# Gate and up products of an FFN in seven block products of sums in place of eight

**Profile.** The page is one execution under the profiler, slowest core; times in us unless marked ns, Lnnn a source line. Parts: engine busy times, 40 slices in busy tenths (PEclk is TensorE's granted clock), DMA queues, the critical chain, the costliest instruction groups (busy, mean ns, idle before and its releaser), DMA issues.

```text
span 3174.5 us, 51614 instructions
## 1 busy us (share of the span) xinstructions
PE 3091.1 (97%) x20426; PEld 2890.9 (91%) x20426; DVE 1573.0 (50%) x3331; ACT 871.7 (27%) x2230; POOL 202.8 (6%) x271
## 2 busy tenths in 40 slices
PE   9999999689999999999999999999999999999999
PEld 7877878669999999999899998888889999999999
DVE  6574737557444454448131322366766454444454
ACT  6343436643111111114222121433444111111110
POOL 0000001012000000003000000011112000000000
PEclk9999999989999999999999999999999999999999
DMA  6222256567111111111313232567661111111111
GB/s 232 92 91 101 74 182 194 159 255 275 61 40 40 40 57 49 53 40 41 116 59 128 83 101 96 181 218 227 207 219 54 40 53 53 53 40 40 40 40 53
DMA packets 152985, 331.18 MB, mean 104 GB/s; under 512 B 18736, under 2 KB 72144, under 8 KB 136904
## 3 DMA queue, kind: packets, MB, share of 16 engines
q1 hardware_dynamic: 134984, 200.20, 18.9%
q0 software_dynamic: 17856, 128.98, 11.8%
HBM read 255.16 MB, written 101.76 MB: 112 GB/s over the span
## 4 chain that ended last, share of the span: by engine, by line
PE 87%; DVE 4%; DMA 4%; SPq 2%; ACT 2%; issue 1%; DVEq 0%; ACTq 0%
PE ps L1065 64%; PE ps L1087 17%; PE ps L1205 1%; DMA ret_s<-zS 1%; DMA chunk<-g_cols 1%; PE ps L1078 1%; PE ps L1388 1%; PE ps L1166 1%; DMA cb<-acc_rows 1%; PE ps L1184 1%; SPq L508 1%; PE ps L1383 0%; ACT sc L839 0%; DVE sc L1554 0%; DVE hL L1443 0%
## 5 line engine op out<-in xcount | busy, mean ns | idle before, releaser
L1065 PE MATMUL ps<-hH,wH 128*128 128x344 f32 x2880 | 921.0, 320 | 2.8 <-issue 2.1
L1065 PE MATMUL ps<-hH,wL 128*128 128x344 f32 x2880 | 919.0, 319 | 0.0
L1065 PE MATMUL ps<-hL,wH 128*128 128x344 f32 x2880 | 918.3, 319 | 0.0
L1065 PEld LDWEIGHTS ps<-hH,wH 128*128 128x128 f32 x2880 | 541.8, 188 | 4.9 <-issue 3.5
L1065 PEld LDWEIGHTS ps<-hH,wL 128*128 128x128 f32 x2880 | 541.0, 188 | 0.0
L1065 PEld LDWEIGHTS ps<-hL,wH 128*128 128x128 f32 x2880 | 540.0, 187 | 0.7
L1437 DVE TENSOR_TENSOR wL<-raw,wH 128x2048 fp32r<-128x2048 f32 x121 | 278.7, 2303 | 337.3 <-ACT wH L740 337.1
L740 ACT ACTIVATE wH<-raw 128x2048 fp32r<-128x2048 f32 x122 | 231.2, 1910 | 745.2 <-PE ps L1065 661.0
L1065 PE MATMUL ps<-hidH,wH 128*128 128x344 f32 x1056 | 339.1, 321 | 0.0
L1065 PE MATMUL ps<-hidH,wL 128*128 128x344 f32 x1056 | 338.2, 320 | 0.0
L1065 PE MATMUL ps<-hidL,wH 128*128 128x344 f32 x1056 | 338.1, 320 | 0.0
(11 more groups left out here) (199 smaller groups left out, 3689.1 us busy)
## 6 DMA issues: line engine op xcount, KB each, us to landing
raw<-in_w POOLq DMA_DIRECT2D x122, 1024.0 KB, 5.2
qkv_rows<-ot SPq DMA_DIRECT2D x72, 256.0 KB, 2.0
zS<-in_state_in SPq DMA_DIRECT2D x32, 512.0 KB, 4.6
ret_s<-zS SPq DMA_DIRECT2D x32, 512.0 KB, 5.4
kv_s<-in_cache SPq DMA_DIRECT2D x2, 8160.0 KB
qkv<-qkv_rows SPq DMA_DIRECT2D x48, 256.0 KB, 4.1
g_cols<-rw SPq DMA_DIRECT2D x48, 172.0 KB, 2.8
v_rows<-rw SPq DMA_DIRECT2D x32, 256.0 KB, 2.1
```

The lines of the kernel that those rows point to most:

```text
L1065: mm = pe.matmul(out, lhs[k][a], rhs[k][b], start=(k == 0 and q == 0), stop=(k == n - 1 and q == 2))
```

**Starting point.**

- time, median of 3 runs: 3178.45 us (3177.24 to 3179.78)
- span of the profiled execution (its own time is not recorded apart from this): 3174.5 us
- TensorE matmul busy: 3091.1 us, 97%
- VectorE busy: 1573.0 us, 50%
- ScalarE busy: 871.7 us, 27%
- GpSimd busy: 202.8 us, 6%
- mean granted TensorE clock: 0.991 of full
- share of the chain that ended last: TensorE, VectorE, DMA: 87%, 4%, 4%

**Reference program.**

```python
def swiglu(h, w_gate, w_up, w_down):
    return (jax.nn.silu(h @ w_gate) * (h @ w_up)) @ w_down

# per layer i
xp = xp + yp            # yp: attention (layer 0) or retention (layer 1)
xp = xp + swiglu(rmsnorm(xp, ffn_norm[i]), f_w_gate[i], f_w_up[i], f_w_down[i])
# the sample tokens xs likewise, with the same weights
```

**Patch.** Tokens are worked in two halves of 512 columns (first, h=1) and 520 (second, h=0), each in two groups of 256 or 260. All 33 FFN weight units are loaded and cut again for the second half. For one turn of 256 hidden columns, gate is a 2 x 2 block product: (two hidden blocks) x (two halves of the model columns) x (two token groups), computed with seven block products of 12 matmuls, in Winograd's form of Strassen's scheme; up likewise. The sums of weight blocks are made by GpSimd, the sums of activation blocks by VectorE and GpSimd, once for each half. Activations are therefore scaled by the norm's factor before the products. Banks 0 to 3 of PSUM take the products, 4 to 7 the down products; a turn's down products run one turn later, token group 0 between gate and up, group 1 after up.

```diff
+R_ORDER = (2, 1, 0)
+HALF0, HALF_W = (0, NS + 512), (NS + 252, 256)
+W_OP = (0, 4, 3, 5, 1, 6, 2)
+P_BANK = (0, 1, 2, 1, 0, 3, 2)
+P_FRESH = (True, True, True, False, False, True, False)
...
 # GpSimd
+            def combinations(u, r0, n0, i):
+                wf = w_ops_f[u]
+                b11, b21, b22, b12 = (raw[:, u, b * BW:(b + 1) * BW] for b in range(4))
+                pool.tensor_tensor(wf[:, 3, 1, :], b12, b11, ALU.subtract).then_inc(f_comb, 1)
+                pool.tensor_tensor(wf[:, 5, 1, :], b22, b12, ALU.subtract).then_inc(f_comb, 1)
+                pool.tensor_tensor(wf[:, 4, 1, :], b22, wf[:, 3, 1, :], ALU.subtract).then_inc(f_comb, 1)
+                pool.tensor_tensor(wf[:, 6, 1, :], b21, wf[:, 4, 1, :], ALU.subtract).then_inc(f_comb, 1)
...
 # ScalarE
+            def ffn_turn(h, r0, n0, i, first=False, final=False, between=None, behind=None):
+                if not first:
+                    act.wait_ge(f_down, at(DOWNS, 0, i, n0))
+                    hidden_hi(h, n0 - 1, i, 1, 1, 1)
+                    hidden_hi(h, n0 - 1, i, 2, 0, 1)
+                    cut_down(2, r0 - 1, i)
+                snapshot(h, n0, i, 0)
+                cut_plain(1, r0, i)
+                cut_combined(1, n0, i)
+                for x in range(4):
+                    gate_silu(h, n0, i, x)
...
+                if not final:
+                    cut_plain(0, r0 + 1, i)
+                    cut_combined(0, n0 + 1, i)
+                if not first:
+                    snapshot(h, n0, i, 1)
+                if behind:
+                    behind()
+                hidden_hi(h, n0, i, 0, 0, 0)
+                hidden_hi(h, n0, i, 3, 1, 0)
...
 # TensorE
+            def product(h, n0, i, u, q, a_base=None, j0=0):
...
+                for kc in range(KH):
+                    for n, (a, b) in enumerate(((0, 0), (0, 1), (1, 0))):
+                        mm = pe.matmul(out, wv[:, W_OP[q], a, kc * P:(kc + 1) * P], parts[b][:, kc, :], start=(P_FRESH[q] and kc == 0 and n == 0),
+                                       stop=(kc == KH - 1 and n == 2), skip_group_check=True)
+                mm.then_inc(f_prod, 1)
...
+            def ffn_turn(h, r0, n0, i, first=False, between=None, a_base=None, j0=0):
+                products(h, r0, n0, i, 0, a_base, j0)
+                if not first:
+                    downs(h, r0 - 1, n0 - 1, i, 0, 2)
+                if between:
+                    between()
+                products(h, r0, n0, i, 1)
+                if not first:
+                    downs(h, r0 - 1, n0 - 1, i, 1, 2)
...
 # VectorE
+            def ffn_turn(h, r0, n0, i, first=False, final=False):
+                if not first:
+                    hidden_lo(h, n0 - 1, i, 3, 1, 1, 1)
+                    hidden_lo(h, n0 - 1, i, 4, 2, 0, 1)
+                middle2(h, n0, i, 0)
+                if not first:
+                    cut_down(2, r0 - 1, i)
+                middle3(h, n0, i, 0)
+                c22(h, n0, i, 0)
+                cut_plain(1, n0, i)
+                c21(h, n0, i, 0)
+                cut_combined(1, r0, i)
+                c12(h, n0, i, 0)
+                if not first:
+                    f_drains(h, n0 - 1, i, 0, range(KC))
+                if not final and not first:
+                    cut_plain(0, n0 + 1, i)
+                middle2(h, n0, i, 1)
+                if not final:
...
+                    cut_combined(0, r0 + 1, i)
+                middle3(h, n0, i, 1)
+                c22(h, n0, i, 1)
+                gated(h, n0, i, 0)
+                gated(h, n0, i, 1)
+                c21(h, n0, i, 1)
+                gated(h, n0, i, 2)
+                hidden_lo(h, n0, i, 1, 0, 0, 0)
+                c12(h, n0, i, 1)
+                gated(h, n0, i, 3)
...
+            def ffn(n, j0):
...
+                ffn_half(1, r0, n0)
+                reciprocal(n, 0, 0, rr2)
+                scaled(n, 0, 0, rr2)
+                f_drains(1, n0, FG - 1, 0, range(3))
+                reciprocal(n, 0, 1, rr2)
+                scaled(n, 0, 1, rr2)
+                f_drains(1, n0, FG - 1, 0, range(3, 6))
+                a_lo(n, 0, 0)
+                scaled(n, 0, 2, rr2)
+                f_drains(1, n0, FG - 1, 0, range(6, KC))
+                first_sum(n, 0)
+                second_sum(n, 0)
+                f_drains(1, n0, FG - 1, 1, range(3))
+                scaled(n, 0, 3, rr2)
+                fourth_sum(n, 0)
+                f_drains(1, n0, FG - 1, 1, range(3, KC))
+                for q in range(1, 7):
+                    a_lo(n, 0, q)
+                ffn_half(0, r1, n1, True)
```

More of the change, by code:

```diff
@@ L101, in drain, with group, at @@
     return i * (per // NB) + (j // NB + 2)
+def group(h, g):
+    c0 = HALF0[h] + g * HALF_W[h]
+    return slice(c0, c0 + HALF_W[h])
+def at(per, c, i, n0):
+    return i * per + (n0 * per + c)
 def residues(a):
@@ L149, in r_stored, with xr_pieces @@
     return h * (16 * r_stores_to(27, b)) + 16 * (r_stores_to(n, b) + 1)
+def xr_pieces(k):
+    return sum(4 if m == 0 else 1 for m in M_ORDER[k::3])
 def tile_columns(m):
@@ L311, in trunk @@
     drained = [sem(f"drained{b}") for b in range(NB)]
-    xr_loaded = [sem(f"xr_loaded{k}") for k in range(3)]
+    rows_loaded = [sem(f"rows_loaded{k}") for k in range(3)]
     x_loaded = [sem(f"x_loaded{t}") for t in range(TG)]
@@ L425, in load, with f_squares @@
                     .then_inc(raw_loaded[s], 16)
+            def f_squares(n, h, sq_, acc_):
+                before, wide = squares_before(stat(n, h)), 2 * HALF_W[h]
+                for k in range(1, KC):
+                    pool.wait_ge(sq_ready, before + k + 1)
+                    if k == 1:
+                        pool.tensor_tensor(acc_[:, 0:wide], sq_[:, 0, 0:wide], sq_[:, 1, 0:wide], ALU.add).then_inc(sq_used, 2)
+                    else:
+                        pool.wait_ge(sq_used, before + k)
+                        pool.tensor_tensor(acc_[:, 0:wide], acc_[:, 0:wide], sq_[:, k % 2, 0:wide], ALU.add).then_inc(sq_used, 1)
@@ L439, in _ @@
                 for tl, n in ((0, P), (1, 83)):
-                    pool.tensor_tensor(bK[0:n, k, tl, :], bK[0:n, k, tl, :], bQ[0:n, k, tl, :], ALU.mult).then_inc(b_prod, 1)
+                    pool.tensor_tensor(bK[0:n, k, tl, :], bK[0:n, k, tl, :], bQ[0:n, k, tl, :], ALU.mult).then_inc(pool_made, 1)
             load(mixing, 2)
-            square_sums(1)
+            ffn(1, J_WO, False)
             second = U_R1 // SLOTS + 1
-            with pool.Fori(mixing + 1, second) as r:
-                for s in range(SLOTS):
-                    load(r, s)
             def r1_loads(h, us):
@@ L463, in _ @@
             with pool.Fori(0, RH) as h:
-                load(h, 0, first)
-                load(h, 1, first)
+                load(h, 0, first, FG)
+                load(h, 1, first, FG)
                 for ch in range(8):
@@ L470, in _ @@
                     pool.tensor_tensor(rsq[:, 0, :], rsq[:, 0, :], rsq[:, 1, :], ALU.add).then_inc(rsq_added, 1)
[L471 to L475, removed]
+                load(h, 2, first, FG)
+            ffn(3, J_RO + (RH - 1) * RO_J, True)
         @block.sync
@@ L714, in _ @@
                 chunk_loads(h)
[L717 to L726, removed]
+            sp.wait_ge(f_drain, at(DOWNS, DOWNS, 0, TURNS + FG))
+            sp.dma_start(y[:, :, HALF0[1]:T], xT[:, :, HALF0[1]:T]).then_inc(copied, 16)
+            sp.wait_ge(f_drain, at(DOWNS, DOWNS + KC, 0, 2 * TURNS - 1))
+            sp.dma_start(y[:, :, group(0, 0)], xT[:, :, group(0, 0)]).then_inc(copied, 16)
+            for k in range(KC):
+                sp.wait_ge(f_drain, at(DOWNS, DOWNS + KC + k + 1, 0, 2 * TURNS - 1))
+                sp.dma_start(y[:, k, group(0, 1)], xT[:, k, group(0, 1)]).then_inc(copied, 16)
             sp.wait_ge(copied, 16 * (G + 4 * G + TG - 1 + KC))
@@ L923, in _, with f_squares @@
[L923 to L927, removed]
+            def f_squares(n, h, sq_, j0=None):
+                before, cols, wide = squares_before(stat(n, h)), slice(HALF0[h], HALF0[h] + 2 * HALF_W[h]), 2 * HALF_W[h]
+                for k in range(KC):
+                    if j0 is not None:
+                        act.wait_ge(drained[(j0 + KC + k) % NB], drain(j0 + KC + k))
+                    if k >= 2:
+                        act.wait_ge(sq_used, before + k)
+                    act.activation(sq_[:, k % 2, 0:wide], xT[:, k, cols], ACT.Square).then_inc(sq_ready, 1)
@@ new lines, in f_roots, with a_hi @@
+            def f_roots(n, h, rr_, banks):
+                e, width = stat(n, h), HALF_W[h]
+                act.wait_ge(sum_done, sums_before(e) + 1)
+                for g in range(2):
+                    act.activation(rr_[:, g, 0:width], ps[:, banks[g], 0:width], ACT.Sqrt, bias=epsb, scale=1.0 / D).then_inc(root_ready, 1)
+            def a_hi(n, h, q):
+                e = stat(n, h)
+                if q == 0:
+                    act.wait_ge(f_prep, PREPS * e + SCALED[0])
+                if q == 1:
```

(162 more changed lines are left out.)

521 lines of the change are left out of this document (348 added, 173 removed).

**After the run.** New time over old: 1.0224, so slower.

The changed kernel takes 3249.61 us (3247.86 to 3251.2, four runs) against 3178.44 us: a ratio of 1.0224, 95% interval 1.021 to 1.0239. It is 71 us slower. The profiled execution took 3251.07 us, its span is 3249.4 us.

What follows compares the result with a forecast made beforehand. TensorE was taken as the limit in both FFN stages. 123 us from fewer products less 10, 24, 32, 16 and 22 gave 19 us saved, raised to 28 for VectorE slipping work between waits: 3150 us, range 3105 to 3190.

Steps and rivals of the forecast that it cites:

- The gain in the turns: FFN turns: 168 matmuls at each width, 39.7 us a group for gate and up in place of 45.3; 123 us saved.
- Turns nearly full: Steady half turns: about 25 us of VectorE beside 31 us of matmuls keeps TensorE nearly fed; 10 us allowed for late sums.
- The rival that GpSimd's weight sums would make every half turn late: Half turns: VectorE late by 2 us in each of 44, 88 us, time about 3230 us; slower was given 0.16.
- The seams: Starts and ends of FFN halves: operands must be normalised and summed before products; terms of 24, 32, 16 and 22 us.
- the two entries: Start of each FFN: the 15 us of projection left cover part of the operand making; 12 us exposed, twice.
- the two changes of halves: Middle of each FFN: the last down products wait for drains queued behind the operand making; 16 us, twice.
- the second half's squares: Second turn of each FFN: these squares hold up ScalarE; 8 us, twice.
- the rest: Last down products, the hand-over to retention and first turns add 22 us.
- VectorE's chain: Before each half's products: two reciprocals, sixteen scalings, three sums and seven low parts, about 30 us of VectorE.
- the 15 us of projection: Projection work left for TensorE at each FFN entry, taken to cover part of VectorE's operand making, leaving 12 us exposed.

**Why the prediction was wrong.**

The forecast was a gain of 28 us, 3150 us within 3105 to 3190; the kernel took 3249.61 us, 71 us more than before. The main cause: at the start of each half of each FFN, VectorE makes the operands of the block products (scalings, sums, low parts, some 32 us) in one chain, at the first entry with the squares ahead of it, while TensorE has little or nothing left to do. The starts and ends of the halves cost about 180 us, where the turns between gain 109. When each half's scalings were done twice, 27 us more of VectorE work, the time rose by 30.4 us; when the second half took over the first half's operands, it fell by 80 us (9 of them from narrower groups) to 3169.6 us, just under the kernel before.

- **The gain in the turns: right, a little too large.** Said: 117 and 119 ns a matmul at 256 and 260 columns, 123 us saved. Measured: nine half turns of 264 matmuls in 281.52 us, 31.28 us each at 256 columns, 31.70 at 260, 62.98 for both against 67.95 before: 109 us. Per matmul that is 118.9 and 120.4 ns (the chain has 48 down matmuls in 5.71 us and 84 products in 9.99), 0.464 ns a column at 256 where 344 columns took 0.457: there is a small part that doesn't shrink with the width. The Trainium skill's page "TensorE: Matmul & The Clock Gate" (Wait — 56ns, not 53.3ns?) has such a fixed part, about 2.5 ns beside the columns at 2.4 GHz; by its formula 256 columns would take 109 ns, an estimate, and the trace's 118.9 ns decides. Doing one of the seven products twice cost 119.9 us, so the scheme's gain is real inside the turns.
- **Turns nearly full: right.** Said: 25 us of VectorE beside 31 us of matmuls, 10 us lost in all. Measured: 24.4 us of VectorE in 31.28, and not one gap of TensorE in four stretches of about 290 us. The rival that GpSimd's weight sums would make every half turn late did not happen.
- **The seams: the step that failed.** Said: 24 us at the two entries, 32 at the two changes of halves, 16 for the second half's squares, 22 for the rest, 94 in all. By the chain of waits the entries, up to the first down products of their second turns, took 104.7 and 115.9 us for 49 and 71.5 us of matmuls at full pace, 56 and 44 too much (40 was said for the two together, with the squares); the changes of halves took 90.3 and 91.0 us for 57.4, 33 too much each (32 was said for the two together); the hand-over to retention took about 24 us too much. That is about 190 us, of which the kernel before lost little; the spans, 75 us apart although the turns gain 109, give 184.
- **Why the entries were mis-sized.** The length of VectorE's chain was right (31.7 us from the first scaling to the last low part in the first layer, "about 30" was said). What was wrong was what it delays. First, its start: squares, roots and a weight cut put the first scaling at 720.5 us, 23 us after the attention's last matmul at 697.7 us, so that more than half of the 15 us of projection that were to cover it had run; TensorE itself stood 7.5 us there for the sum of squares. Second, what waits for its end: the first drain of gate products stands behind all seven low parts in VectorE's order, so the last four gate products, 5.9 us, run only after the chain. Third, what begins after that: GpSimd's sums for the next gate weights start when the last gate product is done, and with ScalarE's and VectorE's cuts take 12 us (758.7 to 770.5 us), in which the up products wait 4.1 us. Besides, four scalings that met GpSimd's sums took 4.7 us longer than alone. A chain of waits was priced by its longest link, with the links at its two ends left out.
- **The second half's squares: right in kind, too small.** Said: 8 us in each second turn. TensorE waited 11.7 and 11.4 us there. With one square in place of eight those waits were gone and the time fell by 32 us: 7.9 and 12.7 us in the second turns, 10 at the first entry and 1.5 at the second. For the squares at an entry the sum had no term.
- **The lower clock had no term in the sum, and what it costs stays open.** TensorE's granted clock fell to 1.2 GHz in the long gaps (0.50 of full from 739 to 745 us, 0.76 as the mean of the first entry), and behind them matmuls of 256 columns started 213 ns apart in place of 119; outside the turns TensorE was busy some 51 us longer than its matmuls there take at full pace. A part of that costs nothing: with the gaps at the entries filled by matmuls of ones the clock stood at full while VectorE made its operands (727 to 745 us), and the kernel took 3252.6 us, since VectorE decides when the next products begin. But behind the gaps that were left the clock was down there too (the last four gate products of the first turn took 8.54 us in place of 5.90), so the price of the lower clock as a whole isn't shown. At the changes of halves nothing was tried.
- **A theory of ours that fell in part.** That the wait for the root was the main part of the entries: with the norm's factor left out (in the kernel whose second half reuses operands) the time fell by only 8.4 us. At the second entry VectorE's order puts the chain behind a drain of the projection, and it began 3.5 us earlier. At the first entry it began 12.5 us earlier after the attention's end, but the weights then came late.

**What to carry to other kernels.**

A scheme that saves matmuls but needs operands summed and cut beforehand must be priced at its starts as well as in its steady turns: count the whole chain from the last input to the last operand, with what stands before it and behind it in the same engine's order, and see what TensorE has left to do meanwhile. Splitting the tokens doubles the number of such starts; here two halves in two layers, at over 30 us each, took back more than one product in eight could give. When an engine is idle before a slow-clock stretch, see who decides the next start before the clock is blamed.

**What the runs showed of the hardware that had not been expected.**

VectorE's operations on two SBUF inputs are held up for long when GpSimd works on SBUF. In the changed kernel four scalings of 256 columns took 1.66 us alone, and 6.36 us beside GpSimd's sums (VectorE, then GpSimd, at the first entry):

```profile
731.82 1.66 DVE L2053 SCALAR_TENSOR_TENSOR aF<-xT,gains,aHF 128x256 f32<-128x256 f32 x4
...
736.64 6.36 DVE L2053 SCALAR_TENSOR_TENSOR aF<-xT,gains,aHF 128x256 f32<-128x256 f32 x4
...
784.63 4.04 DVE L2146 TENSOR_TENSOR hidL<-ut,hidH 128x256 fp32r<-128x256 f32 x1 [11.79 <-ACT hidH L1119]
```

```profile
738.48 1.45 POOL L548 TENSOR_TENSOR w_up_f<-raw 128x512 f32<-128x512 f32 x1
739.88 1.44 POOL L549 TENSOR_TENSOR w_up_f<-raw 128x512 f32<-128x512 f32 x1
741.29 1.44 POOL L551 TENSOR_TENSOR w_up_f<-raw,w_up_f 128x512 f32<-128x512 f32 x1
...
784.68 1.27 POOL L548 TENSOR_TENSOR w_up_f<-raw 128x512 f32<-128x512 f32 x1
785.91 1.26 POOL L549 TENSOR_TENSOR w_up_f<-raw 128x512 f32<-128x512 f32 x1
787.13 1.25 POOL L551 TENSOR_TENSOR w_up_f<-raw,w_up_f 128x512 f32<-128x512 f32 x1
```

The Trainium skill's page "SBUF — State Buffer" (Who interferes with whom) says that a VectorE instruction with two SBUF inputs contends with a GpSimd instruction that reads SBUF, and its section Summary: rules for kernel authors that the second to issue blocks until the first is done. The scalings agree: the last three took about 1.48 us each, one GpSimd operation. VectorE's drains, with one of their inputs in PSUM, took 0.41 to 0.43 us beside such operations in a steady turn (851 to 855 us). The last VectorE row took 4.04 us in place of 0.42, three GpSimd operations in a row and not one. The slowed scalings make VectorE's chain some 4.7 us longer at each entry. And a float32 matmul of ones appears in the trace as two instructions: 46 such matmuls, put into a gap, are 92 instructions in 10.44 us.
